# Attention: the row maximum as a contraction row of the scores' matmul

### Which function is being tuned?

```python
s = jnp.einsum('bhrnqd,bhrnkd->bhrnqk', q_blk, k_band) * dh ** -0.5 - slopes * distance
s = jnp.where(valid, s, -jnp.inf)
m = jnp.max(s, axis=-1, keepdims=True)
e = jnp.exp(s - m)
o = jnp.einsum('bhrnqk,bhrnkd->bhrnqd', e, v_band) / jnp.sum(e, axis=-1, keepdims=True)
```

### What does the change do?

The maxima of a unit, eight columns of a 32-column tile, are turned by VectorE in squares of 32x32, and four small DMAs bring the turned rows into partition 96 of the queries' operand `qa`; partition 96 of the keys' operand `ka` holds -1, so the product of both subtracts the maximum, and the separate matmul and GpSimd's diagonal matrix are gone. The selected blocks' rows move to partition 97. Maxima are computed two chunks (first stage) or one chunk (second) earlier. Reloads of keys and queries wait for the last scores instead of the last values' matmul, values are reloaded by themselves, the first loads of `qb` and `kb` go ahead of the setup, and the first stage's index ramp opens GpSimd's work.

```diff
-    SEL0 = 96
+    TOP = 96
+    SEL0 = 97
+    TC = 32
...
-    AHEAD, EARLY = (4, 0) if branches[0].group == 1 else (5, 2)
+    AHEAD, EARLY = (4, 2) if per_head else (5, 3)
...
-        shift = st.sb("shift", [P, 2, W], F32R)
-        top = st.sb("top", [P, U, 2, S])
+        ident_r = st.sb("ident_r", [P, P], F32R)
+        top = st.sb("top", [P, U, TC])
+        turned = st.sb("turned", [P, U, TC])
...
-                    early = of_unit[u][0] - AHEAD - S + x * (S - 1) // S
+                    early = of_unit[u][0] - AHEAD - EARLY - S + x * (S - 1) // S
...
+        row_events = {}
+        for u in range(U):
+            row_events.setdefault(max(at for at in maxima_at if pieces_of[u][-1] in maxima_at[at]), []).append(u)
...
-            sp.wait_ge(setup, 7)
             for s in range(H):
-                load_q(0, s)
+                load_qb(0, s)
                 if s < SETS:
-                    load_k(0, s)
+                    load_kb(0, s)
+            sp.wait_ge(setup, 9)
+            for s in range(H):
+                load_qa(0, s)
+                if s < SETS:
+                    load_ka(0, s)
                     load_v(0, s)
 
-            reload = sorted([(last_of_set[s], load, s) for s in range(SETS) for load in (load_k, load_v)] +
-                            [(last_of_head[h], load_q, h) for h in range(H)], key=lambda r: r[0])
+            def load_row(it, back, u):
+
+                _, hh, br, strip = units[u]
+                sp.wait_ge(turned_done, it * U + (u + 1 - back * U))
+                if br:
+                    sp.nop(nofuse=True)
+                    earlier = units.index((0, hh, 0, strip))
+                    sp.wait_ge(s_done, it * C + (of_unit[earlier][-1] + 1 - back * C))
+                to = qa[TOP:TOP + 1, hh, strip * W:(strip + 1) * W].rearrange("o (x c) -> o x c", c=P)
+                for b in range(0, P, TC):
+                    sp.dma_start(to[:, :, b:b + TC].bitcast(F32), turned[b:b + S, u, :]).then_inc(row_in[u], 16)
+
+            reload = [(last_of_set[s] - AHEAD, s_done, last_of_set[s], load, s) for s in range(SETS) for load in (load_ka, load_kb)]
+            reload += [(last_of_head[h] - AHEAD, s_done, last_of_head[h], load, h) for h in range(H) for load in (load_qa, load_qb)]
+            reload += [(min(last_of_set[s], C - 1), pv_done, last_of_set[s], load_v, s) for s in range(SETS)]
+
+            for c in range(-C, 0):
+                for u in row_events.get(c, []):
+                    load_row(0, 0, u)
             with sp.Fori(1, ROUNDS) as it:
-                for done, load, s in reload:
-                    sp.wait_ge(pv_done, it * C + done - C)
-                    load(it, s)
+                for c in range(C):
+                    for u in row_events.get(c, []):
+                        load_row(it, 1, u)
+                    for u in row_events.get(c - C, []):
+                        load_row(it, 0, u)
+                    for at, sem, done, load, s in reload:
+                        if at == c:
+                            sp.wait_ge(sem, it * C + done - C)
+                            load(it, s)
+            for c in range(C):
+                for u in row_events.get(c, []):
+                    load_row(ROUNDS, 1, u)
 
         @block.gpsimd
...
+            if dilated:
+                nc.gpsimd.iota(temp(1).bitcast(I32), pattern=[[-1, SEQ]], base=SEQ - P, channel_multiplier=1).then_inc(iota_done, 1)
...
-            ident4 = ident[:].rearrange("p (o c) -> p o c", o=1).to_broadcast([P, S, P])
-
-            with pool.Fori(0, ROUNDS) as it:
-                for u in range(U):
-
-                    pool.wait_ge(top_done, it * U + u + 1)
-                    pool.nop(nofuse=True)
-                    nc.gpsimd.tensor_tensor(shift[:, u % 2, :].rearrange("p (n c) -> p n c", c=P), ident4,
-                                            bcast(top[:, u, 0, :].rearrange("p (n o) -> p n o", o=1), P), ALU.mult)\
-                        .then_inc(shift_done, 1)
...
-                    pe.wait_ge(shift_done, it * U + u + 1)
+                    pe.wait_ge(row_in[u], (it + 1) * 64)
                 if not cold(it, c, RB):
                     pe.wait_ge(p_done, it * C + c - RB + 1)
                 tok, key = slice(i0 * P, (i1 + 1) * P), slice(j * P, (j + 1) * P)
-                t0 = i0 - strip * S
-                parts = [(kb[:, s, key], qb[:, hh, tok], 0, w), (ka[:, s, key], qa[:, hh, tok], 0, w),
-                         (minus_one[:], shift[:, u % 2, t0 * P:(t0 + w) * P], 0, w)]
+                parts = [(kb[:, s, key], qb[:, hh, tok], 0, w), (ka[:, s, key], qa[:, hh, tok], 0, w)]
...
+            act.wait_ge(setup, 7)
+            for s in range(SETS):
+                nc.scalar.activation(ka[TOP:TOP + 1, s, :], base[TOP:TOP + 1, :], ACT.Copy, scale=0.0, bias=-1.0).then_inc(setup, 1)
...
+                at = half * S + x
                 dve.wait_ge(m_done, it * M + m + 1)
-                ins = nc.vector.tensor_reduce(top[:, u, half, x:x + 1], ps_m[:, m % 2, 0:w * P], AX.X, ALU.max)
-                ins.then_inc(piece_done, 1)
+                nc.vector.tensor_reduce(top[:, u, at:at + 1], ps_m[:, m % 2, 0:w * P], AX.X, ALU.max).then_inc(piece_done, 1)
                 if m == pieces_of[u][-1]:
                     dve.wait_ge(piece_done, it * M + m + 1)
-                    ins = nc.vector.tensor_tensor(top[:, u, 0, :], top[:, u, 0, :], top[:, u, half, :], ALU.max)
-                    ins.then_inc(top_done, 1)
+                    nc.vector.tensor_tensor(top[:, u, 0:S], top[:, u, 0:S], top[:, u, half * S:half * S + S], ALU.max)\
+                        .then_inc(top_done, 1)
+                    dve.wait_ge(top_done, it * U + u + 1)
+                    if not cold(it, 0, 1):
+                        dve.wait_ge(row_in[u], it * 64)
+                    nc.vector.transpose(turned[:, u, :], top[:, u, :]).then_inc(turned_done, 1)
```

More of the change, by code:

```diff
@@ L1447, in attention_stage @@
         base = st.sb("base", [P, SEQ])
-        ident_r, minus_one = (st.sb(n, [P, P], F32R) for n in ("ident_r", "minus_one"))
-        shift = st.sb("shift", [P, 2, W], F32R)
-        top = st.sb("top", [P, U, 2, S])
+        ident_r = st.sb("ident_r", [P, P], F32R)
+        top = st.sb("top", [P, U, TC])
+        turned = st.sb("turned", [P, U, TC])
         pr = st.sb("pr", [P, R, W])
@@ L1467, in attention_stage @@
             st.sem(n) for n in ("bias_step", "bias_done", "bias_tr", "cols_hi", "cols_done", "iota_done"))
-        block_row, setup, m_done, piece_done, top_done, shift_done, s_done, p_done, hi_done, lo_done, pv_done, v_hi_done = (
-            st.sem(n) for n in ("block_row", "setup", "m_done", "piece_done", "top_done", "shift_done", "s_done", "p_done", "hi_done",
+        row_in = [st.sem(f"row_in{u}") for u in range(U)]
+        block_row, setup, m_done, piece_done, top_done, turned_done, s_done, p_done, hi_done, lo_done, pv_done, v_hi_done = (
+            st.sem(n) for n in ("block_row", "setup", "m_done", "piece_done", "top_done", "turned_done", "s_done", "p_done", "hi_done",
                                 "lo_done", "pv_done", "v_hi_done"))
@@ L1541, in _, with q_of, load_qa @@
         def _(sp):
[L1542 to L1546, removed]
+            def q_of(it, s):
+                return [part.rearrange("(i s) r t -> i s r t", s=H)[bass.ds(it, 1), s, :, :].rearrange("o r t -> (o r) t")
+                        for part in qT]
+            def load_qa(it, s):
+                qv = q_of(it, s)
+                for to, of in ((qa[0:HA, s, :], qv[0]), (qa[HA:HA + 2, s, :], qv[1][HD:HA, :])):
                     sp.dma_start(to.bitcast(F32), of).then_inc(q_in[s], 16)
@@ L1550, in load_q, with load_qb, load_ka @@
                     sp.dma_start(qa[SEL0:SEL0 + N_SLC, s, :].bitcast(F32), blocks).then_inc(q_in[s], 16)
-            def load_k(it, s):
+            def load_qb(it, s):
+                qv = q_of(it, s)
+                for to, of in ((qb[0:HD, s, :], qv[0][0:HD, :]), (qb[HD:P, s, :], qv[1][0:HD, :])):
+                    sp.dma_start(to.bitcast(F32), of).then_inc(q_in[s], 16)
+            def load_ka(it, s):
                 hi, lo = kv_of(it, s)[0]
                 for to, of in ((kc[0:HA, s, :], hi), (kc[HA:HA + 2, s, :], hi[HD:HA, :]),
-                               (ka[0:HD, s, :], lo[0:HD, :]), (ka[HD:HA, s, :], hi[HD:HA, :]), (ka[HA:HA + 2, s, :], hi[HD:HA, :]),
-                               (kb[0:HD, s, :], hi[0:HD, :]), (kb[HD:P, s, :], hi[0:HD, :])):
+                               (ka[0:HD, s, :], lo[0:HD, :]), (ka[HD:HA, s, :], hi[HD:HA, :]), (ka[HA:HA + 2, s, :], hi[HD:HA, :])):
@@ L1557, in load_k, with load_kb @@
                     sp.dma_start(to.bitcast(F32), of).then_inc(k_in[s], 16)
+            def load_kb(it, s):
+                hi, lo = kv_of(it, s)[0]
+                for to in (kb[0:HD, s, :], kb[HD:P, s, :]):
+                    sp.dma_start(to.bitcast(F32), hi[0:HD, :]).then_inc(k_in[s], 16)
             def load_v(it, s):
```

(10 more changed lines are left out.)

### What did one profiled run look like?

One profiled execution on the slowest core, in us unless ns is written; L12 is line 12 of the kernel. 1 busy time (PEld: TensorE's weight loads), 2 busy tenths in 40 slices (PEclk: granted clock), 3 DMA queues, 4 the chain that ended last, 5 costly groups with the idle time before them and its releaser, 6 DMA issues. The chain is left out here.

```text
span 3648.1 us, 44194 instructions
## 1 busy us (share of the span) xinstructions
PE 3272.8 (90%) x16394; PEld 2740.2 (75%) x16394; DVE 1613.4 (44%) x2983; ACT 1202.3 (33%) x2477; POOL 145.0 (4%) x183
## 2 busy tenths in 40 slices
PE   8997574877989999999899657999998899999999
PEld 6886574666878888888788556887877778888887
DVE  3132775545423232323542066887886423232323
ACT  4233342434212121212442155665665222121211
POOL 0000000000000000000000121111110000000000
PEclk9998786989999999999999678999999999999999
DMA  4344002232022212111363603212111022222212
GB/s 139 108 110 119 18 6 62 57 71 67 12 70 68 65 61 72 64 58 52 87 179 91 119 4 68 54 40 46 45 26 53 5 71 73 61 64 65 71 55 93
DMA packets 264523, 241.54 MB, mean 66 GB/s; under 512 B 41432, under 2 KB 203224, under 8 KB 264312
## 3 DMA queue, kind: packets, MB, share of 16 engines
q1 hardware_dynamic: 264312, 238.73, 24.2%
HBM read 193.52 MB, written 45.15 MB: 65 GB/s over the span
## 5 line engine op out<-in xcount | busy, mean ns | idle before, releaser
L404 PE MATMUL ffn_acc<-m_hi,ffn_w_hi 128*128 128x512 f32 x1408 | 435.8, 391 | 18.7 <-DVE ffn_w_lo L485 18.7
L404 PE MATMUL ffn_acc<-m_lo,ffn_w_hi 128*128 128x512 f32 x1408 | 434.9, 390 | 0.0
L404 PE MATMUL ffn_acc<-m_hi,ffn_w_lo 128*128 128x512 f32 x1408 | 434.7, 390 | 0.0
L485 DVE TENSOR_TENSOR ffn_w_lo<-ffn_raw,ffn_w_hi 128x1024 fp32r<-128x1024 f32 x88 | 107.9, 1226 | 737.7 <-ACT ffn_w_hi L444 737.7
L444 ACT ACTIVATE ffn_w_hi<-ffn_raw 128x1024 fp32r<-128x1024 f32 x88 | 93.3, 1060 | 750.2 <-PE ffn_acc L404 737.0
L1722 ACT ACTIVATE at_pr<-at_ps_s 128x512 f32<-128x512 f32 x480 | 224.2, 467 | 329.7 <-PE at_ps_s L1655 327.4
L1130 PE MATMUL in_acc<-in_w_hi,in_hT_hi 128*128 128x512 f32 (+1 forms) x832 | 329.5, 396 | 1.4 <-DVE in_w_lo L1261 1.4
L1132 PE MATMUL in_acc<-in_w_hi,in_hT_lo 128*128 128x512 f32 (+1 forms) x832 | 323.9, 389 | 0.0
L1131 PE MATMUL in_acc<-in_w_lo,in_hT_hi 128*128 128x512 f32 (+1 forms) x832 | 323.4, 389 | 0.0
L1812 DVE TENSOR_TENSOR at_p_lo<-at_pr,at_p_hi 128x512 fp32r<-128x512 f32 x480 | 272.5, 585 | 111.0 <-ACT at_p_hi L1729 110.5
L404 PEld LDWEIGHTS ffn_acc<-m_hi,ffn_w_hi 128*128 128x128 f32 x1408 | 265.5, 189 | 74.5 <-DVE ffn_w_lo L485 19.5
(11 more groups left out here) (304 smaller groups left out, 5717.8 us busy)
## 6 DMA issues: line engine op xcount, KB each, us to landing
ffn_d_raw<-in_ffn_w_down SPq DMA_DIRECT2D x176, 256.0 KB, 2.8
ffn_raw<-in_ffn_w_gate SPq DMA_DIRECT2D x44, 512.0 KB
ffn_raw<-in_ffn_w_up SPq DMA_DIRECT2D x44, 512.0 KB
in_raw<-in_hy_w_in SPq DMA_DIRECT2D x56, 256.0 KB
proj<-in_nat SPq DMA_DIRECT2D x40, 256.0 KB
in_raw<-in_nsa_w_in SPq DMA_DIRECT2D x40, 256.0 KB
at_qa<-q1T_hi SPq DMA_DIRECT2D x16, 264.0 KB
x_sb<-in_x SPq DMA_DIRECT2D x8, 512.0 KB, 6.0
```

Of the source, the lines that this page charges most:

```text
L404: ins = nc.tensor.matmul(acc[:, m, half, :].rearrange("p (t c) -> p t c", c=P), w[:, m, k, :], h[:, half * S:(half + 1) * S, k, :], start= ...
```

### How fast was the old version?

| | |
|---|---|
| time, median of 3 | 3653.8 us (3650.79 to 3654.49) |
| profiled execution / its span | 3649.84 us / 3648.1 us |
| TensorE / VectorE / ScalarE / GpSimd busy | 3272.8 / 1613.4 / 1202.3 / 145.0 us |
| scores of the first stage run | from 641 to about 880 us |
| scores of the second stage run | from about 2220 to 2786 us |
| subtraction for the low part of the probabilities on VectorE, 2300 to 2700 us: 128x512 / 128x384 / 128x256 | 683 / 551 / 679 ns (means) |
| GpSimd's product for a unit's diagonal matrix, same stretch | 1132 ns (mean), 45 of them |

### Faster or slower?

The kernel now needs 0.73% less time.

The changed kernel takes 3624.23 us (median of four, 3623.29 to 3627.31) beside 3652.3 us before; the ratio is 0.9927, 95% interval 0.9914 to 0.9939. That is 28 us less, where 70 were forecast. The gain and the loss are in different stages, so the stages are read one by one. A first stage runs here from the first maxima product to the first transpose of the output projection behind it; a second stage from the first maxima product with the causal rows to the start of the last chunk's scores.

What follows compares the result with a forecast made beforehand. TensorE was taken to set the pace in both attention stages. Removed columns 79 us, plus 11 for waits and index ramp, minus 20 given back, made 70 us: 3,584 us expected, from 3,553 to 3,625.

Steps and rivals of the forecast that it cites:

- The removed columns, counted at 79 us: TensorE, both attention stages: 336 score products of 512 columns at 0.235 us go, about 17 us in the first, 62 in the second.
- 20 us of waits: Both stages: some 20 us given back from the gain for waits between the engines and late maxima rows.
- VectorE "at about nine tenths busy": Second stage: with TensorE shorter, VectorE comes to about nine tenths busy, from 82.56 of 100 us.
- squares to turn: VectorE: the 80 turned squares of the maxima cost an estimated 10 us.
- lose GpSimd as a neighbour: VectorE loses GpSimd beside it in exchange for the squares; its 256-wide subtractions had taken longer than its 384-wide ones.
- The reload "starts some two or three chunks sooner": First stage: reload and its reader both come sooner, the reader two chunks, so the 33.8 us operand wait hardly goes.
- The first stage was forecast to give about 25 us: First stage: about 17 us from removed columns and 8 us from waits.
- The wait for GpSimd's product, 11.7 us in the first stage, "should go": First stage: this wait goes as maxima come two chunks earlier; 8 us counted for the stage's waits.
- The index ramp that opens the setup: Setup: the first stage's index ramp, now opening it, saves 3 us.
- The strongest way to end slower: Rows queue behind reloads of up to 2 MB, most of 80 units wait over 1.3 us; near 3,680 us; slower 0.07.

### Why was the prediction right in direction and wrong in size?

**Main cause.** The kernel is faster because 480 score products are gone from TensorE: with only these left out (and the exponential scaled so that nothing overflows), the kernel before took 36 us less, 3611.33 beside 3647.61. The whole change brought only 28 us, because the first stage lost 14.2 us by it (252.58 to 266.81) while the second gained 32.2 (574.30 to 542.10). In the first stage SyncE issues the reload of a head's operands behind the other head's row of maxima, for which it waits; with only these two issues exchanged, that stage took 243.06 instead of 266.81 us and the kernel 3608.9.

**The removed columns, counted at 79 us: mis-sized as a gain.** The prediction priced the columns by the spacing of two matmuls and took all of it as gained, but for 20 us of waits. The price itself holds for the second stage. Summed in the trace of before over 383 recorded products, from the start of each to the start of TensorE's next instruction, the removed product takes 66.2 us there, against 62 forecast. But the time from each product that adds a mask's columns (the last of a chunk's scores, where it has one) to the next instruction grows from 50.7 to 79.2 us in all, by the same sum, and 5.5 us more are spread over the rest: 66.2 - 28.5 - 5.5 = 32.2 us.

TensorE arrives sooner and waits for VectorE, mostly for the low parts of the probabilities: of the 34 us that did not come in this second stage, the trace puts 24.9 to these waits, which rise from 17.7 to 42.6 us. The products alone, left out of the kernel before, raise them as much, to 41.8 us, and that stage then gains 25.2 us. The prediction had set aside 20 us for waits in both stages; in the second alone 34 us were missing. Cutting VectorE's two long instructions to a quarter of their columns in the changed kernel took 48 us out of that stage and the waits down to 4.1 us. Not all of these 48 us are the change's doing. With the maxima alone cut, the kernel before gained 29.9 us there and the changed one 33.4. The low parts were not cut in the kernel before, so that they hold back the missing half is read from the waits and not shown by a run.

**VectorE "at about nine tenths busy" in the second stage: not so.** It is busy 449.29 of 542.10 us after, 83%, as it was 82% before, and still holds TensorE for 42.6 us. The prediction looked for a full engine; the wait is made chunk by chunk, behind reductions and subtractions of up to 0.69 us each. Its busy time fell although 64 squares to turn came to it in that stage (0.21 us each; the 80 of both stages take 17 us, where 10 were estimated), mainly because the subtraction of 256 columns takes 418 ns after instead of 679. The prediction had said that VectorE would lose GpSimd as a neighbour: with only the score product removed and GpSimd's product kept, the subtraction still took 674 ns. That may be why the whole change gained 7 us more in that stage than the removed product alone; no run tests it by itself.

**The reload "starts some two or three chunks sooner", so that the wait for reloaded operands hardly changes: the step that failed.** I read the new semaphore and not the queue of instructions in front of it. SyncE reaches the reload at 669.73 us, behind the start of the head's last values' matmul (668.92), although the scores that it waits for had been issued by 662.05. The start stayed where it was in the order of the work, its reader (the next head's maxima products) moved two chunks forward, and the six waits grew from 33.8 to 51.0 us instead of hardly changing. With these maxima alone put back where they stood before, the wait was 36.7 us and the first stage took 254.22 us; with the reload issued ahead of the row the wait was gone. The first stage was forecast to give about 25 us, and it is 39 us off: the largest part of the miss.

How the 14.2 us come about can be read from the windows. TensorE is idle 23.4 us longer than before, of which 17.2 are the wait for operands and 5.3 waits for VectorE's maxima. It is busy only 9.2 us less (190.78 after 199.98), although the removed products alone took 16.9 us off (183.09 in the kernel before without them). The other 7.7 us go with TensorE's granted clock, which the prediction left out: its mean is 0.85 in this stage after and 0.90 in the other two kernels, and TensorE worked 45.7 us at the lower of its two levels, where it was 31.3 us with only the products left out. No run changed the clock by itself. With those maxima put back, 12.9 us still stand between that stage and the 241.29 us of the kernel before without its products: 7.3 are busy time, with the clock at 0.88, and 5.7 are idle time, in which TensorE waits on VectorE for 8.1 us instead of 0.3.

**The wait for GpSimd's product, 11.7 us in the first stage, "should go": it changed its name.** It became 12.0 us for the rows' DMAs, as a row now takes a turn on VectorE (0.21 us), four issues of 0.57 us and a landing. The index ramp that opens the setup was put at 3 us; about 0.7 us came, as the stage's predecessor ended 3.6 of the 4.3 us sooner.

**The strongest way to end slower, rows that queue behind reloads: near, but not taken.** Rows behind reloads do wait, 6 to 8 us a head when the reload goes first, and this is a real price of moving the maximum by DMA; in the kernel as changed the program's order keeps rows ahead, so it is the operands that wait.

**The range.** The measured 3624.23 us lies within the forecast's range, but only 0.8 us from its upper end. That is luck: no term of the prediction gave a first stage that loses time.

### What carries over to other kernels?

A semaphore that is reached sooner moves a transfer only if nothing in the issuing engine's program stands in front of it; list what that engine waits for and issues ahead of it, and compare the start of the issue, not of the condition, with the reader. A saving on the engine that sets the pace is worth its time only up to where the next engine's work falls due: here half of it came in one stage, with that engine 82% busy. A small transfer on the critical path should be priced beside the bulk transfers that run at that moment, not by its landing time alone.

### What did the runs show of the hardware?

- Issued by GpSimd, a DMA of 0.5 KB within SBUF landed in 1.6 us (median) and in 6.2 us while a reload of 2 MB ran on another queue; each took SyncE 573 ns to issue and GpSimd 518.
- A VectorE subtraction with two SBUF operands of 256 columns took 679 ns on average with GpSimd's product about and 418 without it, between 2300 and 2700 us. The mean hides two cases: 17 of the 56 ran into a product of GpSimd and took 1265 ns on average, the other 39 took 424. The 384-column one took 551 and 550, although 22 of its 56 overlap a product: all 22 start before the product, and all 17 of 256 columns during it. The lines show one meeting in the kernel before: the first subtraction starts ahead of the product and keeps its time, the second starts during the product and ends 0.3 us after it. The Trainium skill, SBUF — State Buffer, section Terms, describes a port pair that both engines arbitrate for, held for the full instruction; the trace agrees, with these numbers.

```profile
2310.93 0.55 DVE L1812 TENSOR_TENSOR at_p_lo<-at_pr,at_p_hi 128x384 fp32r<-128x384 f32 x1
...
2311.16 1.22 POOL L1606 TENSOR_TENSOR at_shift<-ident,at_top 128x512 fp32r<-128x512 f32 x1 [9.50 <-DVE at_top L1806]
...
2311.40 1.27 DVE L1812 TENSOR_TENSOR at_p_lo<-at_pr,at_p_hi 128x256 fp32r<-128x256 f32 x1
```

- In and after a wait of 7.96 us for operands TensorE's granted clock fell to the lower of its two levels (0.51 from 682 to 688 us, where TensorE worked 5.95 of 6 us), and then it rose to the full one again (1.00), as these windows of the changed kernel show (clock in the third column from the right):

```profile
674.00:682.00 8.00, 0.09 (x2) 0.00 (x0) 0.29 (x1) 0.15 (x1) 0.00 (x0) 0.73 1.00 195
682.00:688.00 6.00, 5.95 (x21) 5.08 (x21) 2.29 (x6) 1.11 (x2) 0.00 (x0) 0.51 0.00 1
688.00:707.00 19.00, 16.93 (x93) 13.24 (x92) 12.04 (x26) 10.32 (x23) 0.00 (x0) 1.00 0.11 28
```
